# Earlier turns of h2, a reordered first pair and gains multiplied ahead of the mean in a streaming encoder step

## The chip, the cores and the metric

One NeuronCore of a Trainium2 chip runs the whole step as one program. The metric is the device time of one execution in microseconds, as the median of several executions; lower is better. One further execution is taken with the hardware profiler, and all rows below come from it.

## The reference

A layer of a streaming encoder on 1024 new frames of one stream and 16 frames each of 8 running streams (1152 rows in all, 1024 channels, float32). The part that matters here:

```python
mix = concat([fox_attention, lru_block, band_attention]) @ w_out
x   = x + rms_norm(mix, norm_g[1])
h2  = rms_norm(x, norm_g[2])
gate, val = split(h2 @ w_up)                    # 1024 -> 2 x 3072
gate_c = causal_dwconv(gate)                    # along time, 3 taps
f   = (gelu(gate_c) * val) @ w_down             # 3072 -> 1024
x   = x + rms_norm(f, norm_g[3])                # rms_norm(f, g) = f * rsqrt(mean(f*f) + eps) * g
```

## The kernel before

The 1152 rows are nine tiles of 128. The program is written by hand for each engine, with semaphores between them; each engine takes its instructions strictly in the order of the code. Float32 products are made of three passes over a high and a low part of each operand (`hi`, `lo`), where the low part is the difference that VectorE forms (helper `subtract`, L1398).

**Output projection and h2.** For each tile t, TensorE forms the product with `w_out` (L2303). ScalarE squares it and sums (L1290), VectorE normalises it and adds the residual: this is x1 (L1838, L1841). ScalarE squares x1 (L1306), VectorE scales it to y2, the rows of h2 (L1853). GpSimd's queue stores x1 to memory (L972); ScalarE overwrites x1 with the next tile's squares only when that store has landed. TensorE turns y2 of tile t - 1 (`turn_y2`, eight transposes of 128 x 128, helper line L1955) right behind the product of tile t, into two banks of PSUM: banks 4 and 5 for even tiles below the last, 0 and 1 for odd ones and the last.

The tiles 0 to 5 are taken as three pairs. When both tiles of a pair are turned, ScalarE copies parts out of PSUM (`halves_hi`), VectorE forms low halves and four sums of the pair (`halves_lo`, which raises `h2_sums`; from there on nothing of the pair is read from PSUM), ScalarE rounds the sums (`sums_hi`), and VectorE forms their low parts (`sums_lo`, which raises `h2_split`). On VectorE, y2 of tile 2, 4 and 6 stands between `halves_lo` and `sums_lo` of the pair before it. Tiles 6 to 8 are split singly (`lo_of_turned`, which raises `h2_split` too).

**Up projection.** 24 steps n, called pairs in the code because each forms a gate and a value of 128 channels. For the six tiles that stand in pairs the products are formed by seven half-size products P1 to P7 instead of eight (L2319), and for the other three tiles by a gate and a value product G and V of double length (L2330). The first step has the order P1 P5 P6 P2 P7 G V P3 P4, with the turn of tile 8 behind P2; the later ones P1 P5 P6 G P7 P2 V P3 P4. VectorE adds the products (`first_combined` L1771, which P7 waits for; `value_of_second_tiles` L1776 and L1778, which P3 waits for; `gate_of_second_tiles` L1786; `value_of_first_tiles` L1792, which P6 of the next step waits for), convolves (L1805 to L1810) and multiplies (L1821 to L1823). In between it prepares the weights of step n + 1: `sums_123` (L1730 to L1733) first waits for both loads of raw weights, `early_lo`, `gate_2_lo` and, a step later, `late_lo` follow. ScalarE copies P1 out of PSUM (L1261), applies gelu (L1254) and rounds the late weights (L1246), in this order. SyncE starts the loads of step n + 1 when the late weights of step n are split.

**Down projection and end.** The product with `w_down` (L2416) runs in four blocks over the nine tiles, each in two halves of 512 columns. VectorE adds the halves into `f_acc` (L1922). In the last block ScalarE squares and sums each tile (L1389, L1390), and `finish` takes the reciprocal (L1928), scales by it and the gains (L1932) and adds x1, which was loaded back (L1933). The last tile is finished in two halves, and SyncE stores each half as soon as it is ready (L834).

Of the kernel before, what the change touches and what calls it, by code (L numbers as in the profile page):

```python
# [20 lines left out]
F32 = mybir.dt.float32  # L21
F32R = mybir.dt.float32r
BF16 = mybir.dt.bfloat16
ALU = mybir.AluOpType
# [3 lines left out]
P = 128  # L28
D = 1024
# [5 lines left out]
NT = T // P  # L35
# [11 lines left out]
NB = FT // KB  # L47
# [228 lines left out]
def encoder_step(nc, i, o):  # L276
    with ExitStack() as ctx:
        def sb(name, shape, dt=F32, stack=ctx):
            return stack.enter_context(nc.sbuf_tensor(name, shape, dt))

        def sem(name):
            return ctx.enter_context(nc.semaphore(name))
# [118 lines left out]
            f_first_raw = sb("f_first_raw", [P, KB, P], F32, s)  # L401
        with ExitStack() as s:
            square3 = sb("square3", [P, D], F32, s)

        cum_rows = probs[0:H, 0, 0:SEQ]
        one_rows = probs[0:H * NS, 1, 0:SEQ]
# [156 lines left out]
        added = sem("added")  # L563
        x1_loaded = [sem("x1_loaded0"), sem("x1_loaded1")]
        f_sq = sem("f_sq")
        f_scaled = sem("f_scaled")
        y_final = sem("y_final")
        y_last = sem("y_last")
        ffn_turned = sem("ffn_turned")
# [113 lines left out]
        def last_columns(t):  # L683

            return [slice(0, D)] if t < NT - 1 else [slice(0, 512), slice(512, D)]
# [708 lines left out]
        def _(dve):  # L1394
# [463 lines left out]
            def up_pair(n, parity, order, first=False):  # L1858

                if first:  # L1860
                    first_combined(n, order)
                    lo_of_turned(NT - 1)
                    late_lo(n)
                    dve.wait_ge(x1_stored, 16 * NT)
                    dve.memset(gate_pad[:, 0:FH], 0.0)
                else:
                    late_lo(n)
                    multiply(n - 1, product_order(n - 1) if isinstance(n, int) else ORDER)
                    first_combined(n, order)
                sums_123(n + 1, 1 - parity)  # L1870
                value_of_second_tiles(n, order)
                early_lo(n + 1, 1 - parity)
                gate_2_lo(n + 1)
                gate_of_second_tiles(n, order)
                convolve(n, lambda: value_of_first_tiles(n, order))
# [48 lines left out]
            def finish(t):  # L1924

                dve.wait_ge(f_sq, t + 1)
                inv = stat[:, SS3 + t:SS3 + t + 1]
                step(dve.reciprocal(inv, inv))  # L1928
                dve.wait_ge(x1_loaded[t % 2], 16 * (t // 2 + 1))
                for cols in last_columns(t):  # L1930
                    out = f_acc[:, t, cols]
                    step(dve.scalar_tensor_tensor(out, out, inv, gains[:, 0, cols], ALU.mult, ALU.mult))  # L1932
                    dve.tensor_tensor(out, out, x1_back[:, t % 2, cols], ALU.add).then_inc(y_final, 1)  # L1933

            dve.wait_ge(gain3_loaded, 16)
            for n in range(NT * NB):
                b, t = divmod(n, NT)
                if 1 <= n and n + 1 < NT * NB:
                    f_lo_part(n + 1)
                if b < NB - 1 and 3 <= t:  # L1940
                    down_lo_part(KB * (b + 1) + t - 3)
                if b == NB - 1 and t >= 1:
                    finish(t - 1)
                if b >= 1:
                    add_output(n, 0)
                    add_output(n, 1)
            finish(NT - 1)


        @block.tensor  # L1950
        def _(pe):
# [333 lines left out]
            def turn_y2(i):  # L2285

                b0 = turned_banks(i)
                pe.wait_ge(y2_ready, i + 1)
                if i >= 2:
                    pe.wait_ge(h2_split, 5 if i == NT - 1 else i // 2)  # L2290
                for k in range(KD):
                    last = turn(PS[:, b0 + k // 4, (k % 4) * P:(k % 4 + 1) * P], y2[:, k * P:(k + 1) * P])
                last.then_inc(y2_turned, 1)
# [162 lines left out]
```

## Time and profile before

| | |
|---|---|
| median of 3 runs | 1436.72 us (1435.61 to 1437.67) |
| profiled execution | 1434.37 us |
| its span, first to last instruction | 1432.5 us |
| mean granted TensorE clock | 0.993 of full |
| TensorE matmul busy | 1389.5 us (97%) |
| VectorE busy | 808.4 us (56%) |
| ScalarE busy | 509.8 us (36%) |
| GpSimd busy | 65.3 us (5%) |
| chain that ended last | 91% TensorE, 5% VectorE, 2% ScalarE |

How to read it: start times are microseconds from the start of the span. PE is the matmul side of TensorE, PEld its weight loads, DVE VectorE, ACT ScalarE, POOL GpSimd, SP SyncE. In a timeline row the two numbers are start and length; what follows in square brackets is how long the engine stood idle before the row, and which instruction ended that wait. Neighbouring instructions of one kind are merged into one row (x8). PEclk is the clock that TensorE was granted, as a share of 2.4 GHz; 0.50 is 1.2 GHz. A line number belongs to the code printed above, and several operations share the line of a helper.

### The profile page before, as it was taken

To read this page: it belongs to the slowest core of one execution; us is meant where nothing else is said; L and a number is where in the kernel's file an instruction comes from. 1 tells how busy PE (TensorE), PEld (TensorE's weight loads), DVE (VectorE), ACT (ScalarE), POOL (GpSimd) and SP (SyncE) were. 2 spreads that over 40 slices of the span, in tenths; PEclk is the share of its full clock that TensorE was granted. 3 is DMA by queue.
4 is the path that set the end of the run, shared out by engine and by line. 5 is a ranking of instruction groups with operands and counts; after the bars stand their busy time and mean duration, and the time that the engine had idled before them with its cause. 6 is when DMAs were issued, how large, how long until landed. Compare 5 with 4: busy or idle time off the path is not lost.

```text
span 1432.5 us, 20928 instructions
## 1 busy us (share of the span) xinstructions
PE 1389.5 (97%) x8233; PEld 1255.6 (88%) x8233; DVE 808.4 (56%) x1337; ACT 509.8 (36%) x806; POOL 65.3 (5%) x112
## 2 busy tenths in 40 slices
PE   7999999989999998999999999999999999999997
PEld 7999988957677777999999999999999888888886
DVE  6315543257877656666766676676767522333355
ACT  6324444156567434323232222323333332212122
POOL 3000002112100000000000000000000000000000
PEclk9999999999999999999999999999999999999999
DMA  7122112226323321222121212212122712333135
GB/s 249 66 60 59 52 63 85 94 60 223 103 78 110 111 89 59 77 75 88 50 92 46 92 60 77 81 56 92 46 92 87 253 45 74 106 87 105 46 113 187
DMA packets 113384, 131.93 MB, mean 92 GB/s; under 512 B 5546, under 2 KB 93387, under 8 KB 113174
## 3 DMA queue, kind: packets, MB, share of 16 engines
q1 hardware_dynamic: 103736, 97.61, 21.6%
q0 software_dynamic: 9584, 33.41, 6.8%
q8 instruction: 47, 0.77, 0.2%
q14 instruction: 17, 0.14, 0.0%
HBM read 100.23 MB, written 30.77 MB: 91 GB/s over the span
## 4 chain that ended last, share of the span: by engine, by line
PE 91%; DVE 5%; ACT 2%; issue 1%; DMA 1%; SPq 0%; ACTq 0%; DVEq 0%
PE PS L2319 24%; PE PS L2416 21%; PE PS L2330 13%; PE PS L1966 10%; PE PS L2067 5%; PE PS L1955 5%; PE PS L2303 4%; PE PS L2142 2%; PE PS L2217 2%; PE PS L1990 2%; DVE x_all L1398 1%; PE PS L2073 1%; PE PS L2259 1%; PE PS L2165 1%; DMA raw<-in_w_up 0%
## 5 line engine op out<-in xcount | busy, mean ns | idle before, releaser
L2319 PE MATMUL PS<-x_all,up_hi 128*128 128x384 f32 x1344 | 261.3, 335 | 3.1 <-DVE val_ab L1778 2.1
L2319 PEld LDWEIGHTS PS<-x_all,up_hi 128*128 128x128 f32 x1344 | 236.3, 189 | 3.7 <-issue 2.4
L2319 PE MATMUL PS<-x_all,up_lo 128*128 128x384 f32 x672 | 144.1, 335 | 0.0
L2330 PE MATMUL PS<-x_all,up_hi 128*128 128x384 f32 x768 | 140.9, 334 | 0.3 <-DVE x_all L1398 0.3
L2330 PEld LDWEIGHTS PS<-x_all,up_hi 128*128 128x128 f32 x768 | 133.8, 188 | 0.6 <-DVE x_all L1398 0.6
L2319 PEld LDWEIGHTS PS<-x_all,up_lo 128*128 128x128 f32 x672 | 119.3, 188 | 0.0
L2416 PE MATMUL PS<-down_x 128*128 128x512 f32 x432 | 106.2, 390 | 0.0
L1398 DVE TENSOR_TENSOR up_lo<-raw,up_hi 128x512 fp32r<-128x512 f32 x96 | 78.8, 822 | 47.6 <-ACT up_hi L1246 41.6
L2416 PE MATMUL PS<-down_hi,down_x 128*128 128x512 f32 x288 | 96.5, 389 | 0.0
L1922 DVE TENSOR_TENSOR f_acc<-f_acc,PS 128x512 f32<-128x512 f32 x54 | 37.1, 686 | 105.1 <-PE PS L2416 105.1
L2416 PEld LDWEIGHTS PS<-down_x 128*128 128x128 f32 x432 | 80.8, 188 | 16.7
L2330 PE MATMUL PS<-x_all,up_lo 128*128 128x384 f32 x384 | 74.3, 334 | 0.0
L1261 ACT ACTIVATE part<-PS 128x384 f32<-128x384 f32 x24 | 11.8, 492 | 168.2 <-DVE val_ab L1792 154.4
L1730 DVE TENSOR_TENSOR up_sum<-raw 128x512 f32<-128x512 f32 x24 | 16.6, 693 | 95.9 <-DMA raw<-in_w_up 93.0
L1236 ACT ACTIVATE up_hi<-up_sum 128x1536 fp32r<-128x1536 f32 x24 | 35.8, 1491 | 92.3 <-DVE up_sum L1733 92.3
L1398 DVE TENSOR_TENSOR down_x<-down_x_raw,down_x 128x768 fp32r<-128x768 f32 (+1 forms) x36 | 37.3, 1045 | 54.0 <-ACT down_x L1342 50.8
L2330 PEld LDWEIGHTS PS<-x_all,up_lo 128*128 128x128 f32 x384 | 67.3, 188 | 0.0
L2416 PEld LDWEIGHTS PS<-down_hi,down_x 128*128 128x128 f32 x288 | 54.1, 188 | 11.3
L2416 PE MATMUL PS<-down_lo,down_x 128*128 128x512 f32 x144 | 56.0, 389 | 0.0
L2416 PE MATMUL PS<-down_x,f_first 128*128 128x512 f32 x216 | 54.3, 395 | 0.0
L1478 DVE TENSOR_TENSOR gate_i<-gate_i,xconv 128x1176 f32<-128x1176 f32 x4 | 5.5, 1384 | 85.2 <-ACT gate_r L1092 85.2
L1966 PE MATMUL PS<-act_hi,w_hi_all 128*128 128x384 f32 x288 | 52.4, 336 | 0.0
(386 smaller groups left out, 2477.8 us busy)
## 6 DMA issues: line engine op xcount, KB each, us to landing
raw<-in_w_up SPq DMA_DIRECT2D x48, 512.0 KB, 5.1
f_scratch<-f_out SPq DMA_DIRECT2D x24, 576.0 KB, 5.7
raw<-in_w_in SPq DMA_DIRECT2D x18, 512.0 KB, 4.4
down_x_raw<-f_scratch SPq DMA_DIRECT2D x24, 384.0 KB, 3.6
down_raw<-in_w_down SPq DMA_DIRECT2D x12, 512.0 KB, 4.8
down_x_raw<-in_w_down SPq DMA_DIRECT2D x12, 512.0 KB, 4.9
f_first_raw<-f_scratch SPq DMA_DIRECT2D x12, 384.0 KB, 3.7
x_in<-in_x_prompt SPq DMA_DIRECT2D x8, 512.0 KB, 5.1
```

The source lines that it names most:

```text
L1236: act.activation(hi, total, ACT.Copy).then_inc(up_hi_ready, 1)
L1398: return dve.tensor_tensor(out, a, hi.bitcast(F32), ALU.subtract)
L1922: dve.tensor_tensor(acc, acc, PS[:, bank_of(2 * n + h), :], ALU.add).then_inc(added, 1)
L1955: return pe.transpose(out, in_, ident[0:rows, 0:rows])
L1966: last = pe.matmul(PS[0:width, banks + c, 0:CW], w(wp, k), acts[ap][:, k, c * CW:(c + 1) * CW], start=(n == 0 and k == 0), stop=(n == 2 an ...
L1990: last = pe.matmul(bank_cols(t % 4, DH), acts[ap][:, k, t * P:(t + 1) * P], w0[wp][:, k, :], start=(m == 0 and k == 0), stop=(m == 2 and k ...
L2067: last = pe.matmul(bank_cols(b0 + c, width), acts[ap][:, k, t * P:(t + 1) * P], moving, start=(m == 0 and k == 0), stop=(m == 2 and k == K ...
L2142: last = pe.matmul(PS[:, 2 * s + b, 0:n_b * P], mix[rows, tile, q * P:(q + 1) * P], kt[rows, t, c0:c0 + n_b * P], start=not masked, stop=True,
L2303: last = pe.matmul(PS[:, mixed_banks(t) + h, :], mix_parts(t)[1 + ap][:, k, :], wout_tile(wp, h, k), start=(m == 0 and k == 0), stop=(m == ...
L2319: last = pe.matmul(PS[:, BANK_OF[name], 0:HALF], (up_hi, up_lo)[wp][:, place, k * P:(k + 1) * P], x_all[:, :, x0:x0 + P], start=begins and ...
L2330: last = pe.matmul(PS[:, BANK_OF[name], 0:HALF], (up_hi, up_lo)[wp][:, places[k // KH], c0:c0 + P], x_all[:, :, x0:x0 + P], start=m == 0 a ...
L2416: last = pe.matmul(PS[:, bank_of(q), :], (f_hi, f_lo)[fp][:, k, :], w[wp][:, h * 512:(h + 1) * 512], start=(k == 0 and m == 0), stop=(k == ...
```

## The change

Three places are edited. First, TensorE's turn of tile i, for i from 2 to 7, no longer waits for `h2_split` (the pair before it split altogether) but for `h2_sums` (its sums formed); the turn keeps its place in the order, and the turn of tile 8 keeps its wait. Second, in the first step of the up projection alone, VectorE runs `value_of_second_tiles` ahead of `sums_123`, the other way round than before. Third, the last tile's rows are multiplied by the gains as soon as each half of them is summed (`gain_last`, into a new buffer `f_gained`), so that `finish` has one operation per half for that tile, which scales by the reciprocal and adds x1.

```diff
@@ finish and the end of the down projection, VectorE @@
-                for cols in last_columns(t):
+                for h, cols in enumerate(last_columns(t)):
                     out = f_acc[:, t, cols]
-                    step(dve.scalar_tensor_tensor(out, out, inv, gains[:, 0, cols], ALU.mult, ALU.mult))
-                    dve.tensor_tensor(out, out, x1_back[:, t % 2, cols], ALU.add).then_inc(y_final, 1)
+                    if t < NT - 1:
+                        step(dve.scalar_tensor_tensor(out, out, inv, gains[:, 0, cols], ALU.mult, ALU.mult))
+                        dve.tensor_tensor(out, out, x1_back[:, t % 2, cols], ALU.add).then_inc(y_final, 1)
+                    else:
+                        dve.wait_ge(f_gained_ready, h + 1)
+                        dve.scalar_tensor_tensor(out, f_gained[:, cols], inv, x1_back[:, t % 2, cols], ALU.mult, ALU.add)\
+                           .then_inc(y_final, 1)
+
+            def gain_last(h):
+
+                dve.wait_ge(added, 2 * NT * (NB - 1) - 1 + h)
+                cols = last_columns(NT - 1)[h]
+                dve.tensor_tensor(f_gained[:, cols], f_acc[:, NT - 1, cols], gains[:, 0, cols], ALU.mult)\
+                   .then_inc(f_gained_ready, 1)
...
-                    add_output(n, 0)
-                    add_output(n, 1)
+                    for h in range(2):
+                        add_output(n, h)
+                        if n == NT * NB - 1:
+                            gain_last(h)
@@ up_pair, VectorE @@
-                sums_123(n + 1, 1 - parity)
-                value_of_second_tiles(n, order)
+                if first:
+                    value_of_second_tiles(n, order)
+                    sums_123(n + 1, 1 - parity)
+                else:
+                    sums_123(n + 1, 1 - parity)
+                    value_of_second_tiles(n, order)
@@ turn_y2, TensorE @@
-                if i >= 2:
-                    pe.wait_ge(h2_split, 5 if i == NT - 1 else i // 2)
+                if i == NT - 1:
+                    pe.wait_ge(h2_split, 5)
+                elif i >= 2:
+                    pe.wait_ge(h2_sums, min(i // 2, 3))
```

## Rows read from the trace of the kernel before

**Rows 1.** Waits of TensorE: line waited for: us in total, times, longest us.
```profile
PE PS L1955 <- DVE x_all L1398: 10.2, 3, 4.9
```

**Rows 2.** Timeline, first turn: start us, us, engine, line, operation, tiles, count [idle before].
```profile
495.70 1.28 DVE L1853 SCALAR_TENSOR_TENSOR y<-x,stat,gains 128x1024 f32<-128x1024 f32 x1
...
497.68 2.36 DVE L1398 TENSOR_TENSOR x_all<-x_sum,x_all 128x1024 fp32r<-128x1024 f32 x2 [0.69 <-ACT x_all L1223]
...
500.18 1.06 PE L1955 MATMUL PS<-ident,y 128*128 128x128 f32 x8 [2.66 <-DVE x_all L1398]
...
512.02 1.03 PE L1955 MATMUL PS<-ident,y 128*128 128x128 f32 x8
```

**Rows 3.** Timeline around the second and the third turn.
```profile
526.61 1.06 PE L1955 MATMUL PS<-ident,y 128*128 128x128 f32 x8 [2.67 <-DVE x_all L1398]
...
550.77 1.29 DVE L1853 SCALAR_TENSOR_TENSOR y<-x,stat,gains 128x1024 f32<-128x1024 f32 x1
...
555.24 1.94 PE L1955 MATMUL PS<-ident,y 128*128 128x128 f32 x8 [4.85 <-DVE x_all L1398]
...
569.27 1.03 PE L1955 MATMUL PS<-ident,y 128*128 128x128 f32 x8
```

**Rows 4.** Stretches: length, busy of PE PEld DVE ACT POOL, PEclk, DMA, GB/s.
```profile
497.50:500.20 2.70, 0.04 (x2) 0.05 (x1) 2.49 (x4) 2.49 (x5) 0.00 (x0) 1.00 0.00 0
...
550.40:555.20 4.80, 0.00 (x0) 0.00 (x0) 4.05 (x6) 3.30 (x5) 0.00 (x0) 0.78 0.00 0
...
594.00:595.30 1.30, 1.30 (x6) 1.30 (x5) 1.30 (x1) 0.00 (x0) 0.00 (x0) 0.52 0.00 0
595.30:597.70 2.40, 2.40 (x10) 2.40 (x10) 2.35 (x7) 0.00 (x0) 0.00 (x0) 0.55 0.00 0
```

**Rows 5.** Timeline of the first pair of the up projection.
```profile
589.49 0.69 DVE L1730 TENSOR_TENSOR up_sum<-raw 128x512 f32<-128x512 f32 x1 [5.92 <-DMA raw<-in_w_up]
...
591.30 0.55 DVE L1776 TENSOR_TENSOR part<-part,PS 128x384 f32<-128x384 f32 x1
...
592.59 1.66 PE L2319 MATMUL PS<-x_all,up_hi 128*128 128x384 f32 x8 [2.10 <-DVE val_ab L1778]
...
599.55 0.55 DVE L1792 TENSOR_TENSOR val_ab<-part,PS 128x384 f32<-128x384 f32 x1
...
600.67 0.49 ACT L1261 ACTIVATE part<-PS 128x384 f32<-128x384 f32 x1 [6.87 <-PE PS L2319]
...
607.92 0.56 DVE L1771 TENSOR_TENSOR part<-part,PS 128x384 f32<-128x384 f32 x1
...
608.79 1.55 PE L2319 MATMUL PS<-x_all,up_hi 128*128 128x384 f32 x8
```

**Rows 6.** Timeline, the same two lines one pair later.
```profile
630.30 0.56 DVE L1771 TENSOR_TENSOR part<-part,PS 128x384 f32<-128x384 f32 x1
...
631.67 1.55 PE L2319 MATMUL PS<-x_all,up_hi 128*128 128x384 f32 x8
```

**Rows 7.** Timeline of the tail.
```profile
1425.17 0.69 DVE L1922 TENSOR_TENSOR f_acc<-f_acc,PS 128x512 f32<-128x512 f32 x1 [2.58 <-PE PS L2416]
...
1427.03 0.16 DVE L1928 RECIPROCAL stat<-stat 128x1 f32<-128x1 f32 x1 [1.18 <-ACT stat L1390]
1427.23 0.75 DVE L1932 SCALAR_TENSOR_TENSOR f_acc<-f_acc,stat,gains 128x512 f32<-128x512 f32 x1
1428.02 0.69 DVE L1933 TENSOR_TENSOR f_acc<-f_acc,x_back 128x512 f32<-128x512 f32 x1
1428.63 0.74 DVE L1932 SCALAR_TENSOR_TENSOR f_acc<-f_acc,stat,gains 128x512 f32<-128x512 f32 x1
...
1429.40 0.69 DVE L1933 TENSOR_TENSOR f_acc<-f_acc,x_back 128x512 f32<-128x512 f32 x1
```

**Rows 8.** Stretch in which the first half of the last rows is stored.
```profile
1429.90:1430.20 0.30, 0.00 (x0) 0.00 (x0) 0.20 (x1) 0.00 (x0) 0.00 (x0) 1.00 1.05 403
```

**Rows 9.** The stores of x1, nine of them, line L972.
```profile
DMA to landing us min/median/max: 2.9/5.3/5.4
```

More of the change, by code:

```diff
@@ L403, in encoder_step @@
             square3 = sb("square3", [P, D], F32, s)
+            f_gained = sb("f_gained", [P, D], F32, s)
         cum_rows = probs[0:H, 0, 0:SEQ]
@@ L565, in encoder_step @@
         f_sq = sem("f_sq")
-        f_scaled = sem("f_scaled")
+        f_gained_ready = sem("f_gained_ready")
         y_final = sem("y_final")
```

## Prediction

> **What bounds the kernel now.** I read the page's busy shares first: TensorE works nearly throughout, the other engines do not, so time can only be won where TensorE stands idle or runs at its lower clock, and behind its last matmul. Next I read TensorE's waits, longest first. The top one is three waits of the transposes of h2 (helper line L1955) for a subtraction on VectorE, 10.2 us together [rows 1]. The timeline around each shows who is last. Then the granted clock in those stretches, then the first pair of the up projection, where the sixth product (P3) waits 2.10 us [rows 5], and last the tail, where no matmul runs any more [rows 7].
>
> Of the three waits two are alike: 2.66 us at 497.5 [rows 2] and 2.67 us at 523.9 [rows 3]. The third, before 555.24, is 4.85 us [rows 3], and behind it TensorE starts at its lower level: the transposes take 1.94 us where those at 512.02 took 1.03 [rows 2, 3].
>
> **The turns of h2.** Before, `turn_y2` of tile 2, 4 and 6 waits until the pair before it is wholly split (`h2_split`). That comes after the two subtractions L1398 from 497.68, 2.36 us together, thus at 500.04, and the turn starts 0.14 later [rows 2]. After, it waits only for the sums (`h2_sums`), which VectorE finishes before it starts that tile's y2, in program order. The turn needs y2 anyway, so the new wait never ends last: what is late next is y2 or TensorE itself.
>
> First pair: y2 ends at 495.70 + 1.28 = 496.98, and 0.14 later, at 497.12, the turn could go; TensorE's own matmuls end at 500.18 - 2.66 = 497.52 [rows 2]. So TensorE does not stop: 2.66 us won, with 0.40 us of slack. The chain in front of y2 starts at the end of the even tile's output product, so it travels with TensorE, and the second pair gives 2.67 in the same way.
>
> Third pair: y2 ends at 550.77 + 1.29 = 552.06, so the turn goes at 552.20 instead of 555.24, 3.04 us earlier; some 1.8 us of the 4.85 remain [rows 3]. One turn with its output product takes 512.02 - 500.18 = 11.84 us at full clock [rows 2], but 569.27 - 555.24 = 14.03 after this wait [rows 3], because the granted clock is 0.78 of full in the wait, which is a fall to 1.2 GHz within it [rows 4]. With a wait of 1.8 us I expect 2.4 GHz throughout: the two waits of 2.66 and 2.67 kept it [rows 2 to 4]. That gives 552.20 + 11.84 = 564.04 against 569.27, 5.23 us in all. If the clock falls even so, 3.04 is left at worst.
>
> Two things could be late in turn. ScalarE's square of tile 4 overwrites x1 and waits for the store of tile 3; that store is issued at about 503.0 and such stores land after 5.3 us, at most 5.4 [rows 9], thus at 508.4, while the product would now end near 497.52 + 11.84 = 509.4. One microsecond of slack. And VectorE's splits, no longer ahead of the turn, are read only by the up projection, which starts two tiles later. Both free. The sum of this part: 2.66 + 2.67 + 5.23 = 10.56 us.
>
> **The first pair of the up projection.** VectorE's queue held the value sums (L1776, L1778) behind `sums_123` of the next weights, and these behind a load that lands at about 589.4; VectorE idles 5.92 us for it [rows 5]. P3 waits for the value sums: it starts at 592.59, 2.10 us late, and 1.4 us on TensorE falls to 0.52 of full clock [rows 4, 5]. After, the two sums (0.55 us each) run inside that 5.92 us; P7, their input, is long finished, as G and V lie between it and P3. The next weights are not delayed, as their load ends last, and the early low parts behind them come 2 x 0.55 = 1.1 us sooner. So the 2.10 us vanish, and the slow stretch with them.
>
> But not all of it reaches the end. The next product that depends on VectorE is P7 of pair 1, which needs the sum L1771, and that ends a long chain: the convolution, the sum L1792 (ends 600.10), the copy of P1 on ScalarE, and in line behind it the table load for gelu, gelu, late weights, multiply [rows 5]. Moved 1.1 us forward, L1792 ends at 599.0; the copy, which now waits for TensorE's slowed P1, can then start at 599.1 instead of 600.67, so everything behind it comes 1.57 earlier. L1771 ends at 608.48 - 1.57 = 606.91, and with 0.14 for the release P7 starts at 607.05 instead of 608.79: 1.74 won [rows 5], counted beside the part above, which moves all of this stretch alike. TensorE itself would be there sooner. A product counts 22.88 / 11 = 2.08 us (seven of them and two of double length make a pair [rows 5, 6]); from 590.49 four take it to 598.8, L1792 lets P6 go at 599.2, and P6 and G take it to 605.4. So some 1.6 us of new idle time stands in front of P7. The slow stretch of before cost 1.30 x 0.48 + 2.40 x 0.45 = 1.7 us [rows 4]. Bounds of the gain: nothing if the clock falls once more in that idle time, 2.1 + 1.7 = 3.8 if the chain is no obstacle. I take 1.7, by the rows of the chain.
>
> Behind it the loop keeps what it has: TensorE needs 631.67 - 608.79 = 22.88 us per pair, VectorE's chain came round in 630.30 - 607.92 = 22.38 when it was itself late [rows 5, 6], so it catches up.
>
> **The tail.** Before, four operations of 0.69 to 0.75 us follow the reciprocal: 1427.23 to 1429.40 + 0.69 = 1430.09 [rows 7]. After, two fused ones remain, and two multiplies by the gains move ahead of the mean. The first falls into VectorE's 2.58 us of idle time before the last sum, which alone is queued behind it; the second into the 1.18 us before the reciprocal, in which ScalarE squares, and only that reciprocal stands behind it [rows 7]. At about 0.7 us each both are hidden; without the cover the second would cost 0.7. The added wait, for the gained rows, is over before the reciprocal. The new end: 1427.23 + 0.75 + 0.75 = 1428.73 with the two in series, 1428.58 with the overlap that the row at 1428.63 shows (it begins 0.61 after the one at 1428.02, which takes 0.69). So 1.36 to 1.51 us. The two last stores come 0.65 instead of 1.4 us apart; 256 KB at 403 GB/s take 0.65 us [rows 8], so the second hardly queues: at most 0.1. I take 1.4.
>
> An operation that waits for nothing thus starts before the one ahead of it has ended [rows 7]. [...]
>
> **The sum.** 10.56 + 1.7 + 1.4 = 13.7 us. The profiled execution took 1434.37 us (span 1432.5) and would take 1420.7. The timed runs have a median of 1436.72, 2.35 above it; taking off the same 13.7 gives **1423.0**.
>
> **The rivals.** (1) The clock falls in one of the waits that are left (1.8 us before the third turn, 1.6 before P7). For it: the wait of 2.10 us was followed by 0.52 of full clock. Against: those of 2.66 and 2.67 were not [rows 2 to 5]. Price: the 1.7 us of the stretch behind P3 at the one, at most the 14.03 - 11.84 = 2.2 us of before at the other: 1424.7 to 1425.2, with both 1426.9. Chance 0.18. The Trainium skill, TensorE: Matmul & The Clock Gate, section What's actually happening, says that the array is throttled by default and recent activity releases it; so every wait left is such a risk, and this trace agrees in two waits of four.
>
> (2) Another wait takes the turns' place: the store of x1 lands later than its 5.4 us [rows 9], or y2's slack of 0.40 is used up. Each microsecond over the slack comes back in each of two pairs, up to 2.66: 1425 to 1428. Against: the store and the loads beside it keep their places relative to the product. Chance 0.07.
>
> (3) The change does not do what it says: the turns also wait for something that the waits view hides, and only the pair and the tail win 3.1 us: 1433.6. Against: at 497.12 all other inputs are there. Chance 0.02.
>
> (4) Slower: the loop is no longer bound by TensorE. If VectorE's chain, started in another phase, took over 22.88 us a pair, TensorE would wait in all 22 pairs behind the first. It has 0.5 us to spare (22.38 against 22.88 [rows 5, 6]); it decides from there, and to end 3 us slower it would have to eat 13.7 + 3 = 16.7 us, 0.76 a pair, thus 1.26 us more in a chain that the change leaves as it is: 1440. Chance 0.02.
>
> **How the numbers follow.** My forecast has 0.71, the rivals 0.29. The forecast's own bounds: 1.7 too much or 2.1 too little in the first pair, runs that differ by 1 us either way. The range takes in rival 1 and most of 2: 1420.5 to 1427.0. A measurement of this kernel tells about 0.2% (2.9 us) from no change; faster by more than that: forecast, rivals 1 and 2 and most of 3, 0.97; within 0.01; slower 0.02.
>
> **What would show it.** The turns of tiles 2 and 4 follow the product without a gap; that of tile 6 waits under 2 us, for y2 (L1853), and takes 1.0 us at full clock. P3 of pair 0 starts without a wait; P7 of pair 1 waits about 1.6 us for L1771. Behind the last reciprocal stand two operations, about 1.4 us. Wrong it would be by a clock below full behind the third turn or P7, by a ScalarE square that waits for a store, or by waits inside the loop.

## The result, and the profile after

The changed kernel takes 1417.59 us, the median of four executions (1416.37 to 1422.41), against 1436.18 us for the kernel before, measured beside it (1435.61 to 1437.67). The ratio is 0.9875, 95% interval 0.9851 to 0.9900, so the kernel is faster by 18.6 us. The forecast was 1423.0 us, 13.7 us off, with a range from 1420.5 to 1427.0: the sign was right, and the gain was larger than the range allowed. Ten executions of the changed kernel were timed in all (the other six in the run `e4_all_again`); they go from 1416.27 to 1423.86 with a median of 1418.8, and seven of them lie under the range.

The profiled execution of after took 1417.00 us. Its page opens with the span and the busy shares (engine, us, share of the span, instructions), and the row of TensorE's granted clock in 40 slices has no slice under 9 tenths. A slice is 35 us long, so a fall of a few microseconds need not show here; the stretches below are needed for that.

```profile
span 1415.2 us, 20928 instructions
PE 1381.6 (98%) x8233; PEld 1249.9 (88%) x8233; DVE 808.0 (57%) x1337; ACT 509.8 (36%) x806; POOL 65.3 (5%) x112
PEclk9999999999999999999999999999999999999999
PE 93%; DVE 3%; ACT 2%; issue 1%; DMA 0%; DVEq 0%; SPq 0%; ACTq 0%
```

TensorE's waits (line, what it waited for, us in total, times, longest). The 10.2 us of [rows 1] are gone. Two lines stand in their place: 1.7 us for y2, and 2.3 us in two waits of P7 for the sum that it needs. Of these two only the longer, 1.37 us in pair 1, is new; the other, 0.95 us at 1095.32 in the last pair, stood in the profile of before as well (0.96 at 1111.19).

```profile
PE PS L2340 <- DVE part L1772: 2.3, 2, 1.4
PE PS L1974 <- DVE y L1854: 1.7, 1, 1.7
```

The three turns that waited, in the timeline (start, us, engine, line, operation, tiles, count, and in brackets the idle time ahead). They answer to [rows 2, 3]. The first two have no wait at all. The third waits 1.73 us for y2, which ends at 542.14 + 1.28 = 543.42, and takes 1.09 us where it took 1.94.

```profile
492.79 1.28 DVE L1854 SCALAR_TENSOR_TENSOR y<-x,stat,gains 128x1024 f32<-128x1024 f32 x1
494.45 1.04 PE L1974 MATMUL PS<-ident,y 128*128 128x128 f32 x8
518.04 1.03 PE L1974 MATMUL PS<-ident,y 128*128 128x128 f32 x8
542.14 1.28 DVE L1854 SCALAR_TENSOR_TENSOR y<-x,stat,gains 128x1024 f32<-128x1024 f32 x1
543.48 1.09 PE L1974 MATMUL PS<-ident,y 128*128 128x128 f32 x8 [1.73 <-DVE y L1854]
```

The first pair of the up projection, beginning with its first product (556.12), answers to [rows 5]. The value sums (569.57, 570.16) stand ahead of VectorE's wait for the weights; P3 starts at 576.43 with nothing in brackets; P7 of pair 1 waits 1.37 us.

```profile
556.12 1.66 PE L2340 MATMUL PS<-x_all,up_hi 128*128 128x384 f32 x8
569.57 0.55 DVE L1777 TENSOR_TENSOR part<-part,PS 128x384 f32<-128x384 f32 x1
570.16 0.55 DVE L1779 TENSOR_TENSOR val_ab<-part,PS 128x384 f32<-128x384 f32 x1
575.25 0.69 DVE L1731 TENSOR_TENSOR up_sum<-raw 128x512 f32<-128x512 f32 x1 [4.54 <-DMA raw<-in_w_up]
576.43 1.55 PE L2340 MATMUL PS<-x_all,up_hi 128*128 128x384 f32 x8
584.31 0.55 DVE L1793 TENSOR_TENSOR val_ab<-part,PS 128x384 f32<-128x384 f32 x1
585.47 1.28 ACT L1255 ACT_TABLE_LOAD   x1
592.20 0.56 DVE L1772 TENSOR_TENSOR part<-part,PS 128x384 f32<-128x384 f32 x1
592.81 1.66 PE L2340 MATMUL PS<-x_all,up_hi 128*128 128x384 f32 x8 [1.37 <-DVE part L1772]
```

The tail answers to [rows 7]: two products with the norm's weights (L1949) run before the reciprocal, and two fused operations follow it instead of four.

```profile
1406.71 0.69 DVE L1949 TENSOR_TENSOR f_gained<-f_acc,gains 128x512 f32<-128x512 f32 x1
1409.98 0.69 DVE L1949 TENSOR_TENSOR f_gained<-f_acc,gains 128x512 f32<-128x512 f32 x1
1411.12 0.16 DVE L1933 RECIPROCAL stat<-stat 128x1 f32<-128x1 f32 x1 [0.45 <-ACT stat L1391]
1411.32 1.41 DVE L1942 SCALAR_TENSOR_TENSOR f_acc<-f_gained,stat,x_back 128x512 f32<-128x512 f32 x2
```

**Where the time went, by the two profiled executions** (1434.37 and 1417.00 us, spans 1432.5 and 1415.2). Four marks cut both spans: the first output product behind the attention stage (462.92 before, 460.01 after), the first up product (570.06, 556.12), P7 of pair 1 (608.79, 592.81) and the end. Up to the first mark after is 2.91 us shorter, between the first two 107.14 - 96.11 = 11.03, then 38.73 - 36.69 = 2.04, then 823.71 - 822.39 = 1.32: 17.3 us. The last three are the parts of the change, 14.4 us together against 13.7 forecast. The first is a stage that the change doesn't touch. Three windows of it (length, busy time of PE, PEld, DVE, ACT, POOL, granted clock, share and rate of DMA), of before,

```profile
296.00:300.00 4.00, 2.30 (x14) 1.03 (x12) 2.50 (x6) 1.75 (x3) 1.91 (x4) 1.00 0.86 253
300.00:304.00 4.00, 3.65 (x18) 2.12 (x16) 2.92 (x9) 2.06 (x6) 0.00 (x0) 0.56 0.90 205
304.00:308.00 4.00, 4.00 (x14) 1.47 (x10) 1.37 (x2) 0.78 (x2) 0.00 (x0) 0.58 0.04 9
```

and of after:

```profile
296.00:300.00 4.00, 2.30 (x16) 1.03 (x12) 2.63 (x6) 1.95 (x4) 1.24 (x4) 1.00 0.91 263
300.00:304.00 4.00, 3.10 (x18) 1.51 (x16) 3.23 (x8) 2.64 (x5) 0.00 (x0) 1.00 0.70 150
304.00:308.00 4.00, 3.01 (x22) 2.00 (x22) 3.61 (x8) 2.87 (x5) 0.00 (x0) 1.00 0.00 0
```

In before's execution the clock is at its lower level, 1.2 GHz, for about 7 us behind a stretch with little work for TensorE (2.30 us of 4); in after's it stays at 2.4 GHz behind the same stretch, with the same instructions. So two questions were open: whether the parts are worth what the two profiles say, and what the clock in stages that nobody changed has to do with the rest of the 18.6 us.

### The profile page after: what moved, and what is told of

Same layout as the page of the kernel before. It is cut to its first block, busy times and chain, and to the rows that moved or that the text cites. A ratio compares the mean times of both kernels' runs of the same rounds, so it can differ in the third digit from the quotient of the medians.

```text
span 1415.2 us, 20928 instructions
## 1 busy us (share of the span) xinstructions
PE 1381.6 (98%) x8233; PEld 1249.9 (88%) x8233; DVE 808.0 (57%) x1337; ACT 509.8 (36%) x806; POOL 65.3 (5%) x112
## 4 chain that ended last, share of the span: by engine, by line
PE 93%; DVE 3%; ACT 2%; issue 1%; DMA 0%; DVEq 0%; SPq 0%; ACTq 0%
PE PS L2340 24%; PE PS L2437 21%; PE PS L2351 14%; PE PS L1985 11%; PE PS L2324 5%; PE PS L2086 5%; PE PS L1974 5%; PE PS L2161 2%; PE PS L2236 2%; PE PS L2009 2%; PE PS L2092 1%; PE PS L2278 1%; PE PS L2184 1%; PE PS L2251 0%; DMA gains<-in_norm_g 0%
## 5 line engine op out<-in xcount | busy, mean ns | idle before, releaser
L2437 PEld LDWEIGHTS PS<-down_hi,down_x 128*128 128x128 f32 x288 | 54.1, 188 | 11.3
```

The source lines that it names most:

```text
L2437: last = pe.matmul(PS[:, bank_of(q), :], (f_hi, f_lo)[fp][:, k, :], w[wp][:, h * 512:(h + 1) * 512], start=(k == 0 and m == 0), stop=(k == ...
```

## The experiments

**The parts alone, on the kernel before.** Theory: the terms of the forecast add up, each for itself. Rival: one part carries nearly all, and the others' gains come back behind them.

Only the turns:

```diff
-                if i >= 2:
-                    pe.wait_ge(h2_split, 5 if i == NT - 1 else i // 2)
+                if i == NT - 1:
+                    pe.wait_ge(h2_split, 5)
+                elif i >= 2:
+                    pe.wait_ge(h2_sums, min(i // 2, 3))
```

> Only the turns wait for the pair's sums; the first pair and the tail are as before. Theory A (what the two traces show in this stretch is all the turns are worth, and the rest of the 18.6 us is TensorE's clock in stages that the change leaves alone, falling in some executions and not in others): the stretch from the first output product to the first product of the up projection takes 96.2 us instead of 107.2, so the time is 11 us under that of before when both have the same clock falls elsewhere, and single executions lie up to 3 us lower or higher with the granted clock listed for each. Theory B (the edit itself changes the clock in the attention stage, which comes before it): no execution of this kernel shows a fall there, every one of before does, and the gain is 14 us steadily.

Measured: 1424.20 us, ratio 0.9921 (0.9902 to 0.9940), executions from 1418.98 to 1425.43; the kernel before beside it 1435.5. So about 11 us are the turns', and the other two parts are small. In its profile the stretch from the first output product to the first up product takes 96.1 us, as in after. But the clock falls in the attention stage here too, at about the place where it fell in before's profile and once more near 370 us, and five of the six executions have a mean clock of 0.996 or less. So the edit of the turns does not keep the clock up in the stage ahead of them, as Theory B would have it.

```profile
296.00:303.00 7.00, 5.36 (x18) 2.00 (x14) 2.63 (x6) 1.95 (x4) 1.90 (x4) 0.52 1.00 245
```

Only the first pair's order:

```diff
+                if first:
+                    value_of_second_tiles(n, order)
+                    sums_123(n + 1, 1 - parity)
+                else:
+                    sums_123(n + 1, 1 - parity)
+                    value_of_second_tiles(n, order)
-                sums_123(n + 1, 1 - parity)
-                value_of_second_tiles(n, order)
```

> Only the order of the value sums and the next weights' sums in the first pair is changed. Theory A: P3 no longer waits and the clock stays up there, P7 of pair 1 waits some 1.5 us; gain 1.7 to 2.1 us beside executions with the same clock falls elsewhere. Rival (the first pair is worth its 2.10 us of wait and 1.7 us of slow clock in full): 3.8 us. Theory B expects the attention stage's clock as before.

Measured: 1434.82 us, ratio 0.9995 (0.9980 to 1.0010), executions from 1428.94 to 1435.95. In its profile P3's wait is gone and P7 of pair 1 waits 1.36 us, as in after, but the time can't be told from no change: the executions of one kernel lie further apart than the term to be measured. The profile shows one thing more. Behind the second turn's old wait the clock fell, so that its transposes took 1.94 us; in the profile of before they took 1.06 behind the same wait [rows 3].

```profile
528.04 1.94 PE L1959 MATMUL PS<-ident,y 128*128 128x128 f32 x8 [2.65 <-DVE x_all L1398]
```

Only the tail (`gain_last` and the fused last operation of the change):

```diff
+                        dve.wait_ge(f_gained_ready, h + 1)
+                        dve.scalar_tensor_tensor(out, f_gained[:, cols], inv, x1_back[:, t % 2, cols], ALU.mult, ALU.add)\
+                           .then_inc(y_final, 1)
```

> Only the gains of the last row block go ahead of the mean. Theory A: from the last reciprocal to the end 4.1 us instead of 5.5, gain 1.3 to 1.5 us, the rest as before apart from clock falls. Theory B: the same gain, with the fall in the attention stage in every execution.

Measured: 1432.79 us, ratio 0.9983 (0.9969 to 0.9997), executions from 1429.21 to 1437.68; in the direction of the forecast, 2.7 us by the medians where 1.4 was expected, with an interval (0.4 to 4.5 us) too wide to size it.

The whole change a second time:

> The whole change once more, unaltered, for the clock of more executions. Theory A: executions with the granted clock at 1.00 take 1416 to 1418 us; some show a fall in the attention stage (clock 0.996 to 0.998) and take 1419 to 1423 us, and beside executions of before with the same falls outside the edited stretches the difference is 14.4 us (11.0 turns, 2.0 first pair, 1.3 tail). Theory B: the attention stage never falls with the change, and the difference is 17 to 19 us whatever the execution.

Measured: 1419.60 us, ratio 0.9899 (0.9880 to 0.9919): 14.5 us by the ratio, 15.9 by the difference of the medians. The six executions stand in three groups, and the mean granted clock of each orders them: 1416.27 and 1417.14 at 1.000, 1419.48 and 1419.71 at 0.996, 1422.68 and 1423.86 at 0.994. The 23 of before beside them go from 1429.90 at 0.996 to 1437.78 at 0.991 in much the same way. The two best differ by 13.6 us.

What follows: the scatter is the clock's, and the small terms need a kernel in which it stands still.

**The attention stage kept busy.** Theory: the part of the gain beyond the forecast, or much of it, is the granted clock in the attention stage, where TensorE has waits of its own. So short matmuls were put into those waits, whose results nobody reads, in both kernels (nothing of the computation is left out):

```diff
+            def keep_busy(bank, n):
+                for _ in range(n):
+                    pe.matmul(PS[:, bank, 0:P], ident_b[:, :], cmask_b[:, :], start=True, stop=True)
...
             pe.wait_ge(out_used, NO)
+            keep_busy(1, 24)
             for m in range(NUNIT):
...
+                if m in (0, 1):
+                    keep_busy(7, 16)
...
+                if m == 17:
+                    keep_busy(5, 20)
```

> The kernel before, with short matmuls that nobody reads (128 x 128, bf16) put into the three waits of the attention stage: 24 ahead of the first scores, 16 behind each of the next two, 20 in the wait near 365 us. They keep TensorE at work there and are no other change. Theory A (falls of the clock in the attention stage are a matter of the single execution, and before pays them like after): the granted clock no longer falls before 460 us, the executions take 1429 to 1433 us and differ less; what is left under full clock stands at the third turn and at P3. Theory B (the edit itself took the fall away): likewise faster, and then the distance to the changed kernel with the same matmuls shrinks to 14.4 us or less.

> The changed kernel with the same short matmuls in the attention stage. Theory A: all executions take 1416 to 1418 us at a granted clock of 0.999 to 1.00; under the kernel before with these matmuls by 13 to 15.5 us, which is 8.4 of waits and 2 to 3 of clock at the turns, 2 at the first pair, 1.3 at the tail. Theory C (the gain above the forecast comes from inside the loop or behind it): 17 us or more is left between the two although the attention stage is the same.

Measured: 1431.93 us for before so filled (ratio 0.9977, 0.9966 to 0.9987; the kernel before beside it 1435.65), and 1417.44 us for after so filled (0.9869, 0.9852 to 0.9886), whose four executions lie between 1416.80 and 1417.76. The windows of before, filled: the attention stage is at 1.00 now, but behind each of the three turns' waits the clock falls, behind the first two as well.

```profile
300.00:304.00 4.00, 3.79 (x36) 2.54 (x34) 3.21 (x8) 2.29 (x5) 0.00 (x0) 1.00 0.78 154
304.00:308.00 4.00, 3.01 (x22) 1.75 (x20) 3.17 (x8) 2.75 (x6) 0.00 (x0) 1.00 0.01 1
500.00:504.00 4.00, 4.00 (x14) 3.16 (x13) 2.85 (x4) 1.44 (x3) 0.53 (x1) 0.70 0.55 164
526.00:530.00 4.00, 4.00 (x16) 3.37 (x15) 3.50 (x4) 1.44 (x3) 0.53 (x1) 0.57 0.18 16
556.00:561.00 5.00, 4.98 (x17) 4.33 (x18) 4.26 (x5) 2.35 (x4) 0.53 (x1) 0.55 0.20 38
```

So with the attention stage steady the change is worth 1431.93 - 1417.44 = 14.5 us, and not the 17 or more of Theory C. (Theories A and B both allow this number; what parts them is the run with the turns alone.) The filling itself gives before 1435.65 - 1431.93 = 3.7 us and after, against the median of its ten executions, 1418.8 - 1417.44 = 1.4. The difference, 2.3 us, is time that after has from a stage which it doesn't change. And the four executions of the filled kernel of after lie within 1.0 us of each other, so single terms can be weighed on it.

**Each term taken back, on the filled kernel of after.** First the third turn alone:

```diff
+                elif i == 6:
+                    pe.wait_ge(h2_split, 3)
```

> The changed kernel with the short matmuls, but the turn of tile 6 waits for the whole split again, as before. By the forecast's step: its wait goes from 1.73 back to 4.9 us, and the clock falls behind it: 5.2 us slower than the changed kernel with the short matmuls. Rival (the clock falls whether the wait is 1.7 or 4.9 us, or in neither): 3.0 us.

Measured: 1422.77 us (1422.43 to 1423.11), ratio 0.9907 (0.9893 to 0.9922): 5.3 us, where the forecast had 5.23. The old row is back, with the wait of 4.85 us and transposes at half speed, and the stretch behind it is at 0.50:

```profile
547.85 1.94 PE L1974 MATMUL PS<-ident,y 128*128 128x128 f32 x8 [4.85 <-DVE x_all L1399]
...
547.80:552.00 4.20, 4.15 (x14) 3.70 (x15) 3.63 (x3) 2.14 (x4) 0.53 (x1) 0.50 0.10 7
```

Then the turns of tiles 2 and 4:

```diff
+                elif i in (2, 4):
+                    pe.wait_ge(h2_split, i // 2)
```

> The changed kernel with the attention stage filled, and the turns of tiles 2 and 4 waiting for the split halves again; the third turn keeps the new wait. Forecast's step (these two waits cost their lengths and keep the clock): 1417.44 + 5.33 = 1422.8 us, granted clock 1.00 at both. Theory that took its place (behind a wait of 2.66 us the clock falls in some executions, and costs up to 1.7 us each time): 1423.0 to 1426.0 us, and a row with a granted clock under 1.00 within 5 us behind one of the two turns in the profile.

Measured: 1424.49 us, ratio 0.9919 (0.9897 to 0.9942), 7.0 us above the filled kernel where the forecast had 5.33. The four executions are 1422.60, 1424.46, 1424.52 and 1425.23: one lies near the price of the two waits alone, three about 1.7 us or more above it. The profile, of an execution among the three, shows why. The first turn waits 2.66 us and goes on at full clock; the second waits 2.63 us, its transposes take 1.94 us, and the stretch behind is at 0.50.

```profile
498.02 1.07 PE L1974 MATMUL PS<-ident,y 128*128 128x128 f32 x8 [2.66 <-DVE x_all L1399]
524.45 1.94 PE L1974 MATMUL PS<-ident,y 128*128 128x128 f32 x8 [2.63 <-DVE x_all L1399]
...
525.50:527.50 2.00, 2.00 (x9) 1.71 (x8) 1.97 (x3) 0.45 (x1) 0.24 (x1) 0.50 0.00 0
```

Then the first pair's order:

```diff
-                if first:
-                    value_of_second_tiles(n, order)
-                    sums_123(n + 1, 1 - parity)
-                else:
-                    sums_123(n + 1, 1 - parity)
-                    value_of_second_tiles(n, order)
+                sums_123(n + 1, 1 - parity)
+                value_of_second_tiles(n, order)
```

> The changed kernel with the attention stage filled, and the first pair's value sum behind the next weights' sums again. Forecast (2.10 of P3's wait and 1.27 of the stall ahead of P7 of the pair go against new waits, 1.7 in all): 1417.44 + 1.7 = 1419.1 us, with bounds 0 and 3.8. The two profiles: 2.04, so 1419.5 us. Theory with the clock behind P3's wait added: up to 1421.2 us where it falls. Rival (the order alone is worth nothing, as the run with the order alone against the kernel before may be read): 1417.4 us.

Measured: 1417.90 us (1417.76 to 1418.61), ratio 0.9878 (0.9857 to 0.9899): 0.46 us, much less than the forecast's 1.7 and than the 2.04 of the two profiles, and by the times alone hardly to be told from nothing. The rows tell more. With the old order P3 waits 1.19 us and P7 of pair 1 waits 0.64, together 1.83; with the new one P3 waits for nothing and P7 1.37.

```profile
575.08 0.69 DVE L1731 TENSOR_TENSOR up_sum<-raw 128x512 f32<-128x512 f32 x1 [5.01 <-DMA raw<-in_w_up]
577.47 0.55 DVE L1779 TENSOR_TENSOR val_ab<-part,PS 128x384 f32<-128x384 f32 x1
578.17 1.65 PE L2345 MATMUL PS<-x_all,up_hi 128*128 128x384 f32 x8 [1.19 <-DVE val_ab L1779]
593.63 1.68 PE L2345 MATMUL PS<-x_all,up_hi 128*128 128x384 f32 x8 [0.64 <-DVE part L1772]
```

What sets P3's wait in the old order is the landing of the next weights, counted from the pair's first product. Here it is 575.08 - 556.53 = 18.55 us and the wait 1.19. In the profile of before the landing came after 589.49 - 570.06 = 19.43 us, the wait was 2.10 and the clock fell behind it [rows 4, 5]; with the tail alone on before, after 19.90, and P3 waited 2.54, again at a clock of 0.66 in the 5 us behind. In the three other profiles with the old order (the turns alone, and both filled forms of before) the landing came after 18.4 to 18.7 us, the waits were 1.08 to 1.35, and the clock stayed at 1.00. Here are the rows with the tail alone:

```profile
593.14 2.06 PE L2334 MATMUL PS<-x_all,up_hi 128*128 128x384 f32 x8 [2.54 <-DVE val_ab L1779]
...
593.00:598.00 5.00, 4.86 (x19) 4.89 (x20) 4.74 (x9) 1.35 (x3) 0.00 (x0) 0.66 0.00 0
```

The same landing also sets when P7 of pair 1 starts. In the four profiles with the old order and the clock at 1.00 it starts 18.55 to 18.58 us after the weights landed (here 593.63 - 575.08), in the seven with the new order 17.56 or 17.57 (after: 592.81 - 575.25), and in the two in which the clock fell behind P3 19.30 (before: 608.79 - 589.49). So with the weights landing at the same moment the new order is worth 1.0 us, and 1.7 where the old one also loses the clock. What the two filled profiles differ by is less, 0.7 by their rows, because the weights landed 0.3 us earlier, counted from the pair's first product, in the one with the old order.

Then the tail, as it was before (`gain_last` goes too; the lines that matter):

```diff
-                    else:
-                        dve.wait_ge(f_gained_ready, h + 1)
-                        dve.scalar_tensor_tensor(out, f_gained[:, cols], inv, x1_back[:, t % 2, cols], ALU.mult, ALU.add)\
-                           .then_inc(y_final, 1)
```

> The changed kernel with the attention stage filled, and the last row's norm as it was: no product with the norm's weights ahead of the mean, and the separate addition at the end. Forecast: 1417.44 + 1.4 = 1418.8 us (1.36 to 1.51); the two profiles say 1.32. Rival (the stores of the last row end the time, whenever they are issued): 1417.4 us.

Measured: 1419.04 us (1418.55 to 1420.24), ratio 0.9886 (0.9865 to 0.9908): 1.6 us, the forecast 1.4.

The four terms are 7.0 + 5.3 + 0.5 + 1.6 = 14.4 us, and the two filled kernels differ by 14.5. Within the scatter of these runs nothing between the parts is left over. The last three of these kernels ran on another chip than the filled kernel of after; the kernel before took 1436.27 us there and 1435.65 here. The profiles show no such difference: from P7 of pair 1 to the end the kernels with the new tail take 822.4 to 822.5 us on either chip.

**The same marks in every profile.** Stretches between instructions that all the kernels have can be compared without the scatter of the times. From the turn of tile 1 to that of tile 5, which takes in the first two turns, before takes 538.43 - 485.59 = 52.84 us and after 529.81 - 482.68 = 47.13:

```profile
485.59 1.03 PE L1955 MATMUL PS<-ident,y 128*128 128x128 f32 x8
538.43 1.04 PE L1955 MATMUL PS<-ident,y 128*128 128x128 f32 x8
...
482.68 1.03 PE L1974 MATMUL PS<-ident,y 128*128 128x128 f32 x8
529.81 1.03 PE L1974 MATMUL PS<-ident,y 128*128 128x128 f32 x8
```

All six profiles in which the new turns follow the product directly have 47.13. With the old turns it is 52.82 with the tail alone, where no clock fell either, 54.37 and 54.43 in the two profiles with one fall (the two turns put back; the pair's order alone), and 56.04 with two (before, filled). So the two waits cost 5.7 us, somewhat more than the idle times 2.66 + 2.67 that the rows give, and each fall behind them costs about 1.6 more. From the turn of tile 5 to that of tile 7 it is 30.84 before and 25.52 after, 5.32 us for the third turn. From P7 of pair 1 to the end it is 823.7 to 823.9 with the old tail and 822.4 to 822.5 with the new one, 1.3 to 1.5 us.

**The waits filled, not removed.** If the clock behind the turns is a cost of its own, it must go when TensorE has something to do in the same waits, with the waits as long as ever. On the filled kernel of before, 48 unread matmuls ahead of each of the three waits:

```diff
                 pe.wait_ge(y2_ready, i + 1)
+                if i in (2, 4, 6):
+                    keep_busy(mixed_banks(i), 48)
                 if i >= 2:
                     pe.wait_ge(h2_split, 5 if i == NT - 1 else i // 2)
```

> The kernel before with the short unread matmuls in the attention stage and, new, 48 more ahead of the h2 wait of each of the turns of tiles 2, 4 and 6 (about 2.6 us of TensorE time in a wait that is there anyway). The waits themselves stay as long as they were. Theory (a wait costs its length, and apart from that a fall of the clock behind it in some executions): the falls behind the three turns go, and what is left above the changed kernel with the same filling (1417.44) is waits alone: 2.66 + 2.67 + 3.04 + 2.04 + 1.32 = 11.7 us, so 1429.2 us, 2.7 us under the kernel before with the attention filled alone (1431.93). Rival (the clock falls somewhere else instead, wherever the next wait is): 1431.5 to 1432.5 us, with a fall at another place of the profile.

Measured: 1428.55 us (1427.99 to 1429.06), ratio 0.9947 (0.9929 to 0.9965), 3.4 us under before with the attention stage filled alone. No row between 490 and 570 us is under 1.00. The first and the third turn still wait for the end of the split, and the second goes on when its matmuls end, about when it would have gone; only what stands ahead of the turns has changed:

```profile
495.47 2.85 PE L2268 MATMUL PS<-cmask_b,ident_b 128*128 128x128 bf16 x48
498.51 1.09 PE L1955 MATMUL PS<-ident,y 128*128 128x128 f32 x8 [0.18 <-DVE x_all L1398]
553.40 1.10 PE L1955 MATMUL PS<-ident,y 128*128 128x128 f32 x8 [0.18 <-DVE x_all L1398]
...
495.00:500.50 5.50, 5.29 (x63) 4.52 (x63) 4.75 (x6) 3.30 (x6) 0.00 (x0) 1.00 0.02 4
546.00:556.00 10.00, 8.09 (x76) 6.84 (x75) 9.14 (x13) 4.33 (x6) 0.00 (x0) 1.00 0.00 0
```

So of the 14.5 us 3.4 are the clock behind the turns, and 1428.55 - 1417.44 = 11.1 are plain waiting. By the marks of the two profiles it is 53.19 - 47.13 = 6.06 at the first two turns, 28.56 - 25.52 = 3.04 at the third, 0.84 in the first pair and 1.47 in the tail, 11.4 together; their spans differ by 1427.2 - 1415.9 = 11.3.

**A version that beats both.** The two waits that the change leaves, 1.73 and 1.37 us, were shortened on the filled kernel of after: the low half of tile 8 runs ahead of tile 6's residual addition, `gate_2_lo` of the first pair behind the convolution, and a gelu of one column at the end of ScalarE's first pair brings its table early.

```diff
+                if t == 6:
+                    mix_lo(t + 2)
                 dve.wait_ge(res_loaded, 16 * (t + 1))
...
+                if first:
+                    act.activation(stat[:, TMP:TMP + 1], stat[:, EPSC:EPSC + 1], ACT.Gelu_apprx_tanh)
```

> The changed kernel with the short matmuls and three edits against the waits that it has left: the low part of the last output tile is formed ahead of the residual add of tile 6 (the copies of the third pair wait for it), the gelu table is loaded by a one-column gelu at the end of the first pair's work on ScalarE, and in the first pair the split of the second gate weights goes behind the convolution. If y2 of tile 6 is what the third turn waits for, its 1.73 us fall to about 0.6; if the chain over L1793 and gelu is what P7 of pair 1 waits for, its 1.37 us fall to about 0.3: 2.2 us under the changed kernel with the short matmuls. If something else ends last there, no change.

Measured: 1415.42 us (1414.86 to 1415.69), ratio 0.9855 (0.9839 to 0.9872), 2.0 us under the filled kernel. The waits are 0.61 and 0.21, 1.12 and 1.16 less, 2.28 together; so both were on the path. In its profile the first turn gives 0.4 back (47.51 between the turns of tiles 1 and 5): ScalarE waited for a store of x1 until 484.08, and y2 came later than TensorE's product.

```profile
543.24 1.09 PE L1981 MATMUL PS<-ident,y 128*128 128x128 f32 x8 [0.61 <-DVE y L1858]
579.00 1.28 ACT L1328 ACT_TABLE_LOAD   x1
```

## Why the prediction was right in its mechanisms and wrong in its time

**The first two turns.** The mechanism was right: no wait, TensorE's own product is last, the release of y2 comes before it. The size was wrong. The prediction took the idle times, 2.66 + 2.67 = 5.33 us, where the marks show 5.7 without any fall of the clock. And it took no fall, on the ground that "the two waits of 2.66 and 2.67 kept it", the full clock. They kept it in the one execution that was profiled. In the five profiles with these old waits the clock fell behind four of the ten: behind both in before with the attention stage filled, behind the second alone with the two turns put back and with the pair's order alone, behind none in before and with the tail alone. Taking both waits away is worth 7.0 us. This step failed in size: an absence of a fall in one execution was read as a property of a wait of that length, and the term got no upper bound.

**The third turn.** Right in every number: some 1.8 us of wait left (1.73), 2.4 GHz throughout, 5.23 us won (5.3 by taking it back, 5.32 by the marks).

**The first pair.** The mechanism was right: the chain on VectorE and ScalarE decides when P7 of pair 1 starts, and P7 has a new wait (1.6 forecast, 1.37 found). The term of 1.7 holds for an execution in which the clock falls behind P3, as it did in the one that was read: there the chain gets 1.0 us shorter, and the clock adds 0.7. In four of the six profiles with the old order P3 waits about 1.2 us at full clock, and only the 1.0 is left; taking the order back gave 0.46, inside the bounds of 0 and 3.8. That the two profiles differ by 2.04 us here looked like a confirmation, and was one for those executions alone: 0.3 of it is that the weights landed earlier in after's.

**The tail.** Right: 1.4 forecast, 1.6 found by taking it back, 1.32 between the two profiles. The two fused operations take 0.75 us each and 1.41 together, so the second begins 0.66 us after the first. By the Trainium skill, VectorE: DVE Perf Modes, section The DRAIN you can't avoid, an operation starts only once the pipe is empty, with the remark that one which isn't held starts earlier; the trace shows that exception.

**The rivals.** The clock did not fall in the waits that are left: the stretches behind 1.73 and 1.37 us are at 1.00 in every profile of after, filled or not. No store took the turns' place in a profile of after. In two of the filled kernels (the third turn put back, the two waits shortened) ScalarE did wait for a store ahead of the first turn, which started 0.2 and 0.4 us later: y2's slack of 0.40 is used up in some executions, at that small price. The change did what it says, and the loop kept its bound: from P7 of pair 1 to the end, after is shorter by the tail and by nothing else that the profiles show.

**The sum.** This is the step that put the time outside the range. By terms the gain is 14.4 us against 13.7: the errors of +1.7, +0.1, -1.2 and +0.2 nearly cancel, and 1436.72 - 14.4 = 1422.3 would have been inside. The rest comes from "taking off the same 13.7" from the median of the timed runs, with all of the 2.35 us by which that median lies above the profiled execution left in. That took it for granted, without a reason, that the stages which the change leaves alone cost the same in both kernels' executions. They did not. Filling the attention stage takes the kernel before from 1436.18 us, its median beside the result, to 1431.93, thus 4.2; the changed kernel's first four executions have a median of 1417.59, only 0.15 above the filled 1417.44. With 14.5 for the change itself that makes the 18.6. Some of it was luck: over all ten executions filling gives the changed kernel 1.4 us and the kernel before 3.7, so that the gain is 14.5 + 2.3 = 16.8, which is 1435.65 - 1418.8. And the range counted on "runs that differ by 1 us either way", where the executions of before go from 1429.90 to 1438.51 and those of after from 1416.27 to 1423.86.

**What stays open.** Whether the changed kernel really loses the clock in the attention stage less often, and if so, why. The instructions there are the same. Of the 51 executions of the kernel before, 38 are slower than the slowest with the stage filled (1433.76); of the ten of the changed kernel, six are (1417.76), and of the six with the turns alone, five have a mean clock of 0.996 or less. So few executions can't tell this from chance, and no run was made to settle it. And what decides, in one execution or another, whether a wait of 2.7 us is followed by a fall: no row shows a cause.

## What to carry to other kernels

A wait on the bounding engine has two prices, its length and the clock behind it, and one profiled execution shows the second only for itself; give a term that rests on "the clock held" an upper bound, taken from a place in the same trace where it fell. A gain that is added up for the stages of a change may be taken off a median only if the other stages cost the same in both kernels; when the executions of a kernel scatter by more than the term to be measured, steady the clock first, here with unread matmuls in the waits of an untouched stage, and weigh the parts on that kernel. Then cut the profiles at instructions that all the kernels have: such a stretch came out at 47.13 us in six profiles whose spans differ by up to 6.6. A wait in front of a chain that is itself nearly late, as at P3 and P7, is worth what the chain gets shorter, not its length.

## What the runs showed of the hardware

- Behind waits of TensorE of 1.73 us and less at the turns, at P3 and at P7 no profile shows a fall of the granted clock. Behind 2.10 and 2.54 us at P3 (once each), and behind 4.85 us at the third turn (five profiles), it fell each time. Behind 2.63 to 2.67 us it fell four times in ten, to 1.2 GHz for a few microseconds (0.50 from 525.5 to 527.5) and at a cost of about 1.6 us, with the same instructions. In the attention stage it also fell in before's profile behind several shorter waits in a row (1.61, 0.37, 1.05 and 0.65 us), and in after's it did not, behind the same four.
- Matmuls that nobody reads keep it up. By the Trainium skill, TensorE: Matmul & The Clock Gate, section What's actually happening, the array is throttled by default and its own activity releases it. The runs agree: with 48 short matmuls in each of three waits no row from 490 to 570 us was under 1.00 and the kernel was 3.4 us faster, and with the attention stage filled four executions of the changed kernel lay within 1.0 us of each other, where its ten unfilled ones lay within 7.6.
- The executions of one kernel are ordered, but for a microsecond or so, by their mean granted clock: on one chip the kernel before went from 1429.90 us at 0.996 to 1437.78 at 0.991.
- The load of ScalarE's table for gelu takes 1.28 us, and a gelu of one column, placed where ScalarE waits anyway, moves it off the path (579.00 us in the last run, instead of 585.47 in after, where gelu stood behind it).
